# The first half of the gate weights loaded earlier in the last chunk of a hybrid retention and dilated attention layer

## What was changed

`load_raw(2 * P_GATE)` is issued in the loop's last pass, behind that chunk's key store in SyncE's program and ahead of its value store, and no longer behind the load of the last two chunks of `kT_far`. It still waits until the buffer's former content (`2 * P_RQK`) has been split.

```diff
                 if i == FIRST_FAR - 1:
                     sp.wait_ge(S["k_stored"], 16 * QUADS * (i + 1))
                     sp.dma_start(kT[:, 0], k_cols[:, FAR_CHUNKS]).then_inc(S["kT_loaded"], 16)
+                if i == CHUNKS - 1:
+                    load_raw(2 * P_GATE)
                 if i >= FIRST_FAR:
                     c = chunk(i)
                     if i == CHUNKS - 2:
@@
             sp.wait_ge(S["k_stored"], 16 * QUADS * CHUNKS)
             sp.dma_start(kT_far[:, 0:2], k_cols[:, 0:2]).then_inc(S["kfar_loaded"], 16)
-            load_raw(2 * P_GATE)
             sp.wait_ge(S["v_stored"], 16 * QUADS * FAR_CHUNKS)
             for n in range(3):
                 load_v_far(n)
```

## The program it belongs to

```python
h    = rms_norm(x, g_pre_mix)
proj = h @ w_in                    # 1024 x 3584
rq, rk, rv, rg, aq, ak, av = split(proj)
ret  = retention(rq, rk, rv) * silu(rg)
att  = dilated_attention(aq, ak, av)  # windows (128,1), (512,4), (2048,16)
x    = x + rms_norm(concat(ret, att) @ w_out, g_post_mix)
h    = rms_norm(x, g_pre_ffn)
x    = x + rms_norm((silu(h @ w_gate) * (h @ w_up)) @ w_down, g_post_ffn)
```

## Where the time went without the edit

| what | before |
|---|---|
| time, median of 3 runs | 588.41 us |
| profiled execution, its own time | 587.95 us |
| span of its slowest core (core 7) | 586.2 us |
| spans of cores 0 to 7 | 580.1, 585.7, 585.5, 578.1, 577.6, 584.3, 579.5, 586.2 us |
| busy on core 7: TensorE, VectorE, ScalarE | 97%, 56%, 45% |
| chain that ended last: TensorE, DMA, VectorE | 88%, 5%, 3% |
| stretch of the last chunk's end to the first far values, core 7 | 285 to 335 us |

### Its profile

How to read it: one execution, slowest core, us unless ns; L and a number is a source line. 1 busy time by engine, 2 the same in 40 slices (tenths; PEclk the granted TensorE clock), 3 DMA queues, 4 the chain that set the end, 5 groups by cost and what they waited for, 6 DMA issues and landing times.

```text
span 586.2 us, 8517 instructions; the slowest of 8 cores (577.6 to 586.2 us)
## 1 busy us (share of the span) xinstructions
PE 570.6 (97%) x3336; PEld 473.7 (81%) x3336; DVE 331.1 (56%) x637; ACT 262.5 (45%) x419; POOL 18.5 (3%) x30
## 2 busy tenths in 40 slices
PE   8899999999999999999997999999999999999996
PEld 6688888888788878888886878787888888888884
DVE  5795444543664456432668537868864454566424
ACT  5767333533343323422545523466755444455322
POOL 0010000000000000000000002100000000000000
PEclk9999999999999999999999899999999999999999
DMA  8964434434334333415979425495653455554001
GB/s 219 327 217 122 104 118 120 168 101 135 95 108 123 107 109 100 134 55 135 325 227 277 141 49 170 118 375 184 212 236 150 172 215 216 215 213 187 32 0 73
DMA packets 39384, 93.60 MB, mean 160 GB/s; under 512 B 9008, under 2 KB 22576, under 8 KB 33456
## 3 DMA queue, kind: packets, MB, share of 16 engines
q1 hardware_dynamic: 36944, 92.87, 48.7%
q10 hardware_dynamic: 2400, 0.18, 0.3%
HBM read 82.53 MB, written 10.50 MB: 159 GB/s over the span
## 4 chain that ended last, share of the span: by engine, by line
PE 88%; DMA 5%; DVE 3%; SPq 1%; issue 1%; ACT 1%; DVEq 0%; POOLq 0%; POOL 0%
PE ps L495 74%; PE ps L530 6%; DMA raw<-in_q_tiles 2%; PE ps L573 2%; DMA raw<-in_gate_halves 2%; DMA k_cols<-k_out 1%; PE ps L502 1%; PE ps L711 1%; PE ps L551 1%; PE ps L822 1%; PE ps L728 1%; SPq L353 0%; PE ps L696 0%; DVE ring L1233 0%; SPq L349 0%
## 5 line engine op out<-in xcount | busy, mean ns | idle before, releaser
L495 PE MATMUL ps<-ring,hT 128*128 128x512 f32 x672 | 159.8, 393 | 0.0
L495 PEld LDWEIGHTS ps<-ring,hT 128*128 128x128 f32 x672 | 123.9, 188 | 27.3 <-issue 2.1
L495 PE MATMUL ps<-ring,h2T 128*128 128x512 f32 x528 | 124.7, 392 | 0.3 <-DVE h2T L1564 0.3
L495 PEld LDWEIGHTS ps<-ring,h2T 128*128 128x128 f32 x528 | 98.2, 188 | 20.6 <-DVE h2T L1564 0.5
L495 PE MATMUL ps<-ring,hT_own 128*128 128x512 f32 x288 | 70.7, 398 | 3.4 <-DVE ring L1306 3.4
L866 ACT ACTIVATE ring<-raw,firsts 128x512 fp32r<-128x512 f32 x104 | 67.0, 714 | 8.4 <-DMA raw<-in_gate_halves 5.9
L1233 DVE SCALAR_TENSOR_TENSOR ring<-raw,firsts,ring 128x512 fp32r<-128x512 f32 x96 | 65.6, 745 | 6.1 <-ACT ring L866 6.0
L495 PEld LDWEIGHTS ps<-ring,hT_own 128*128 128x128 f32 x288 | 53.3, 189 | 15.4 <-DVE ring L1306 2.6
L495 PE MATMUL ps<-down_w,aT 128*128 128x512 f32 x264 | 62.0, 390 | 0.0
L495 PEld LDWEIGHTS ps<-down_w,aT 128*128 128x128 f32 x264 | 49.4, 188 | 10.6 <-DVE aT L1600 0.5
L1177 ACT ACTIVATE silu<-ps,rstd 128x256 f32<-128x256 f32 x22 | 10.4, 473 | 85.3 <-PE ps L495 82.3
(11 more groups left out here) (188 smaller groups left out, 589.2 us busy)
## 6 DMA issues: line engine op xcount, KB each, us to landing
raw<-in_ffn_halves SPq DMA_DIRECT2D x20, 1024.0 KB, 5.8
down_raw<-in_down SPq DMA_DIRECT2D x11, 1024.0 KB, 8.0
xin<-in_x SPq DMA_DIRECT2D x16, 512.0 KB, 3.8
xT<-in_xT SPq DMA_DIRECT2D x14, 512.0 KB, 4.0
k_cols<-k_out SPq DMA_DIRECT2D x64, 64.0 KB, 1.8
raw<-in_out_halves SPq DMA_DIRECT2D x4, 1024.0 KB, 5.8
v_rows<-v_out SPq DMA_DIRECT2D x40, 64.0 KB, 1.9
v_far<-v_rows SPq DMA_DIRECT2D x8, 320.0 KB, 9.0
```

The costliest lines, as they stand in the source:

```text
L495: last = nc.tensor.matmul(dst, stationary(s, k), moving(m, k), start=start and k == ks[0] and n == 0, stop=stop and k == ks[-1] and n == 2)
```

## Expected

TensorE, 97% busy, was taken to set the end. Core 7 gains 4.7 us, but core 5 becomes slowest, leaving 3.8 us: 588.4 - 3.8 = 584.6 us, expected between 583.0 and 587.6.

## On the chip

Run time went down by 1.2%.

The kernel after the change takes 582.23 us (median of 10 runs) against 589.29 us (median of 10 runs of the kernel before): a ratio of 0.9884, with a 95% interval of 0.9867 to 0.9902. The profiled execution took 582.75 us; its slowest core spans 580.9 us, where it was 586.2. A few executions, at 612 us and more, had a lower granted clock on one die or both, and every median and ratio in this document is taken without them.

A forecast was written before the change was run, and what follows sets the result against it.

The forecast's parts named there:

- That the change is faster, and by this path: Gate's load issued 8 us earlier, so ScalarE and VectorE lose their wait and TensorE finds its second transposed sums ready.
- 4.7 us are gained on core 7: TensorE's 4.71 us wait for VectorE before the second transposed sums at 322.90 vanishes, and core 7 keeps the gain.
- Core 5 ends at about 582.4: Core 5, spanning 584.3 us, has only 1.87 us of idle TensorE to lose, so it becomes the slowest.
- That the slowest core sets the time and gives back less than core 7 gains: Core 5 replaces core 7 as slowest, so the program gains 586.2 - 582.4 = 3.8 us rather than 4.7.
- That the far keys have 5.4 us of slack although the gate's megabyte now travels with the last key stores: Far keys, 6.5 us from 297.1, land at 303.6; their scores start at 308.96, leaving 5.4 us of slack.

## Afterwards

### Why the prediction was wrong

The main cause of the gain: before the change, ScalarE and VectorE stood in their programs at the split of a gate panel whose load landed late, and VectorE's following series was late with it, so that TensorE waited up to 4.71 us (core 7) and then ran part of the next matmuls at the lower clock, 1.5 us more. With the load issued 8 us earlier both are gone; everything behind them takes 257.5 to 257.9 us on every core, before and after. Three runs show it: delaying VectorE by 6.27 us in the changed kernel takes the whole gain back (590.59 us against 588.87 for the kernel before; the delay is about 1 us too long); filling TensorE's wait with matmuls in the kernel before, with the load still late, gives 1.4 us (587.47 against 588.87); placing the split behind work that was ready, again with the load late, gives 5.5 us (583.39, from three executions, against 588.87).

- That the change is faster, and by this path: right. On core 7 the load was issued at 289.32 (289.5 was forecast), ScalarE reached the split at 302.16 (302.1 forecast) without waiting, and TensorE began the transposed sums at 317.86 (318.2 forecast).
- "4.7 us are gained on core 7": this term is mis-sized, and it is the step that failed. The wait was priced at its own length, and what the clock does behind it was put at nothing. Behind it the same matmuls took 5.63 us at a granted clock of 0.69 in the profile's 5 us stretch, and 4.14 us at 1.00 in the changed kernel. With 4.71 for the wait, 0.33 for an earlier arrival at it and 1.49 for the clock, 6.5 of the core's 6.6 us (586.2 to 579.6) are accounted for. The sign was in sight: the row by stretch from which core 5's wait was read (313 to 324 us) shows a granted clock of 0.88, 1.3 us of full clock missing.
- "Core 5 ends at about 582.4" and becomes the slowest: wrong by the same term. It ended at 580.4. Its wait of 1.87 us also had the clock fall behind it, and the same matmuls took 5.89 us before and 4.09 after; by the clock, 1.7 us of full speed were missing over two stretches. With that term core 5 would have been put at 584.3 - 1.87 - 1.7 = 580.7 us, the program's gain at 586.2 - 580.7 = 5.5 us instead of 3.8, and the time at 588.41 - 5.5 = 582.9 us. That lies just below the range given, and 582.23 was measured.
- That the slowest core sets the time and gives back less than core 7 gains: right as a rule. The core was another one: core 1 with 580.9 us, half a us above core 5, and both had a wait of 3.3 us at the kernel's start with the lower clock behind it (0.66 from 10 to 15 us), which core 5 did not have in the profiled execution of the kernel before. TensorE still came to the sums on core 5 at 318.76 us, where it was 318.88; that these two agree, and with them the core's end, is in part luck.
- The program against one execution: the forecast took the gain from the profile. In the two profiled executions the slowest core went from 586.2 to 580.9, 5.3 us. The medians are 7.06 us apart, since the profiled execution of the kernel before (587.95 us) is the lowest of its ten, 1.3 us below their median, and that of the kernel after (582.75) is 0.5 above its own. So of the 3.3 us by which the gain went beyond 3.8, the clock term explains 1.7; the rest comes with the choice of execution. Which waits the slower executions of the kernel before had was not seen. In the 17 executions of that kernel measured beside the experiments the slowest core has a mean granted clock of 0.989 to 0.997, mostly 0.992 to 0.994, where core 7 in the profile has 0.997; that would fit one fall of the clock more, and is not shown.
- That the far keys have 5.4 us of slack although the gate's megabyte now travels with the last key stores: right. On core 7 their load, which waits for those stores, was issued at 297.52 instead of 297.10, and on no core more than 2.2 us later; TensorE waited for it nowhere. The value stores behind the megabyte were held up more: the loads that wait for them moved from 297.95 to 300.49 on core 7, and by 2.2 to 5.2 us over the eight cores. Nothing on the path needed them then. The Trainium skill, DMA: Bandwidth & Descriptors, section "Queues, rings and completion order", says that each DMA engine consumes the descriptors of a ring in order, though completion is not first in, first out; that the stores ahead were held up less than those behind, on each of the eight cores, agrees with the first half of that.

On the clock, the Trainium skill, TensorE: Matmul & The Clock Gate, Part 1, says that the lower clock is the default and that activity releases the full one. The trace agrees in kind: on core 7 of the kernel before 1.00 from 313 to 318 us, ahead of the wait, 0.69 from 323 to 328, behind it, 1.00 in the next 5 us, and 1.00 all through where matmuls filled the wait.

### What to carry to other kernels

Price a wait of the engine that sets the end as its own length plus what the clock does behind it, and read the granted clock in the short stretch right behind the wait before summing; here that term was a quarter of the core's gain. Take the forecast of a program's time from more than one execution where its slowest core changes from one to the next. When a load is late, ask not only how to bring it forward but whether the in-order program that stands at it has work that is ready: putting the split behind two rotations gave 5.5 us without touching a transfer.

### What was not expected of the hardware

The clock fell behind waits of TensorE as short as 1.9 us (core 5 of the kernel before) and 2.1 us (core 5 of the changed kernel with VectorE delayed by about 3.1 us), and did not behind waits of 2.1 to 2.4 us on three other cores of that run, nor behind 1.3 us. At the start of the kernel before it fell behind a wait of 2.00 us (core 1) and not behind one of 2.15 us (core 7). Length alone did not decide it in these runs; what did was not tested.

The clock did not fall as soon as TensorE stood still. On core 5 of the kernel before, TensorE resumed at 320.75, and the clock is 1.00 up to 321 us and 0.57 in the four us behind:

```profile
318.00:321.00 3.00, 1.13 (x6) 0.63 (x5) 2.90 (x7) 1.99 (x5) 0.00 (x0) 1.00 1.04 274
321.00:325.00 4.00, 4.00 (x17) 3.43 (x16) 2.96 (x8) 2.87 (x5) 0.00 (x0) 0.57 0.36 150
325.00:328.00 3.00, 3.00 (x21) 2.62 (x21) 3.00 (x5) 2.54 (x6) 0.00 (x0) 1.00 0.00 0
```

The loss came in steps: 1.7 us of full clock were missing with a wait of 1.87 us (core 5) and with one of 4.71 us (core 7) alike, and twice that, 3.4 us, with one of 5.62 us (core 7 of the changed kernel with VectorE delayed by 6.27 us).

The wait for one and the same load differed much between cores that run the same program: in the kernel before, ScalarE stood 5.91 us for it on core 7, 3.00 on core 0, and not at all on core 4.
